# Queries and keys of the even layer as three pairs of seven block products, on rows scaled once

### Which function is being tuned?

```python
def rmsnorm(x, g):
    return x * rsqrt(mean(x * x, axis=-1) + EPS) * g

def even_layer(x, g_norm, w_in, conv_w, b_if, g_head, w_pool, s_pool, w_out):
    p = rmsnorm(x, g_norm) @ w_in                  # 256 x 1024 by 1024 x (7 * 1024 + 8)
    q, k, v, o, z_a, gates, u, z_b = split(p)      # each 1024 wide, gates 8
    qk = silu(causal_conv(concat([q, k]), conv_w)) # 4 taps along the positions
    h = mlstm_chunkwise(qk[..., :1024], qk[..., 1024:], v, gates + b_if)
    y_a = rmsnorm(sigmoid(o) * h, g_head) * silu(z_a)
    y_b = (multiscale_pool(u) @ w_pool) * s_pool * silu(z_b)
    return x + concat([y_a, y_b]) @ w_out
```

### What was edited?

Units 0 and 1 are made as before. The six others become three pairs, each of seven products of a 128-column half of x's turned rows with half a unit of weights, in place of eight such products' worth of work. For it VectorE makes four sums of weights for each pair (`mix_qk`, 128 x 1024 each), and five folds that add the products up out of PSUM (`fold_qk`, 128 x 256 each); ScalarE makes two copies of 256 columns for each pair. x's turned rows are scaled by the norms into `xs` (two passes of 128 x 1024), and the four sums of rows are made of `xs` before the first pair; all further projections read `xs`, and ScalarE's copies carry no scale any more. The last quarter of unit 1 stands behind the spreading of the norms. In the embedding step ScalarE squares x before it keeps the last two quarters of it. Convolutions move: those of units 6 and 7 stand behind the gates on VectorE, and the second silu stands on ScalarE behind the last copies of the values, with a load of the logarithm's table after it.

```diff
@@ embed_tensor / embed_scalar
-        for c in (2, 3):
-            for s in range(2):
-                part(s, c)
+        for s in range(2):
+            part(s, 2)
+        self.last_chunk = lambda s: part(s, 3)
...
-        keep(2)
+        A.preload_act_table_set("natural_log_exp_and_others")
         square(0)
         square(1)
-        keep(3)
-        A.preload_act_table_set("natural_log_exp_and_others")
+        keep(2)
         square(2)
         square(3)
+        keep(3)
@@ even
+QK_ORDER = (1, 7, 2, 6, 5)
+        self.xs = self.yt[:, KT:2 * KT, :]
+        g.qk_slots, g.qk_banks = ((2, 3), (0, 1), (2, 3)), ((2, 3, 4, 6), (5, 7, 0, 1))
@@ even_tensor
+        self.last_chunk(0)
+        M.wait_ge(*g.diag_made(1))
+        for t in range(NT):
+            q = M.matmul(bank(5, P, t * P), c["ones"], g.diag[:, t], start=True, stop=True, skip_group_check=True)
+        q.then_inc(*g.r_spread.up())
+        self.last_chunk(1)
...
+            def product(into, x, w, more=False):
                 for n in range(2):
-                    for k in range(KT):
-                        q = M.matmul(bank(s, T, T * n), self.slots[:, s, k, n * P:(n + 1) * P],
-                                     self.xe[:, k, :], start=(k == 0), stop=(k == KT - 1), skip_group_check=True)
+                    for k in range(HK):
+                        q = M.matmul(into[:, n * P:(n + 1) * P], w[:, k, n * P:(n + 1) * P], x[:, k, :],
+                                     start=(n == 0 and k == 0 and not more), stop=(k == HK - 1), skip_group_check=True)
...
+            if j == 0:
+                M.wait_ge(*g.xs_made(2))
...
+            else:
+                M.wait_ge(*g.qk_folds(5))
+                M.wait_ge(*g.qk_low(1))
+            product(first, xs[:, 0:HK, 0:P], one[:, 0:HK]).then_inc(*g.qk_products.up())
+            M.wait_ge(*g.rows_made(1))
+            M.wait_ge(*g.qk_mix(4 * j + 3))
+            product(fourth, rows[:, 2], two[:, 0:HK]).then_inc(*g.qk_products.up())
+            M.wait_ge(*g.qk_first(j + 1))
+            product(first, xs[:, HK:KT, 0:P], one[:, HK:KT], more=True).then_inc(*g.qk_products.up())
+            M.wait_ge(*g.rows_made(3))
+            product(second, rows[:, 1], t2).then_inc(*g.qk_products.up())
+            product(third, rows[:, 0], t1).then_inc(*g.qk_products.up())
+            M.wait_ge(*g.qk_mix(4 * j + 4))
+            M.wait_ge(*g.qk_folds(5 * j + 2))
+            product(fourth, xs[:, HK:KT, P:2 * P], t4, more=True).then_inc(*self.multiplied[a].up())
+            M.wait_ge(*g.qk_in[j][1])
+            M.wait_ge(*g.rows_made(4))
+            M.wait_ge(*g.qk_folds(5 * j + 3))
+            product(third, rows[:, 3], two[:, HK:KT], more=True).then_inc(*self.multiplied[b].up())
@@ even_scalar
+        silu(0)
         A.wait_ge(*g.projected[0])
         for t in range(NT):
-            q = A.activation(g.gt[:, t], bank(5 * t, 2 * AH, UC), ACT.Copy, scale=r[:, t:t + 1])
+            q = A.activation(g.gt[:, t], bank(5 * t, 2 * AH, UC), ACT.Copy)
...
             q.then_inc(*g.kept.up())
+        silu(1)
+        A.preload_act_table_set("natural_log_exp_and_others")
         A.wait_ge(*g.a_rows(1))
@@ even_vector, the new order
+        mix_qk(0, 1)
+        mix_qk(0, 2)
         V.wait_ge(*self.squared(2 * 4))
...
+        mix_qk(0, 3)
         V.wait_ge(*g.st_exp(1))
...
+        mix_qk(0, 4)
...
         V.wait_ge(*g.rrow_kept(1))
+        for k in range(0, KT, HK):
+            V.tensor_tensor(xs[:, k:k + HK], xe[:, k:k + HK], g.rrow[:, :].unsqueeze(1).to_broadcast([P, HK, T]),
+                            ALU.mult).then_inc(*g.xs_made.up())
...
+        raw_rows(0)
+        raw_rows(1)
+        convolve(0, (0, 1))
+        for n in range(3):
+            fold_qk(0, n)
+        convolve(0, (2, 3))
+        fold_qk(0, 3)
+        mix_qk(1, 1)
+        fold_qk(0, 4)
+        for n in (2, 3, 4):
+            mix_qk(1, n)
+        convolve(1)
+        for n in range(3):
+            fold_qk(1, n)
+        convolve(2, (0, 1))
+        fold_qk(1, 3)
+        fold_qk(1, 4)
+        for n in (1, 2, 3, 4):
+            mix_qk(2, n)
+        convolve(2, (2, 3))
+        convolve(3)
+        for n in range(5):
+            fold_qk(2, n)
+        convolve(4)
+        convolve(5)
         V.wait_ge(*g.gates_kept(1))
...
         V.scalar_tensor_tensor(g.lf[:, :, :], fg, 0.0, g.l2[:, :, :], ALU.min, ALU.subtract).then_inc(*g.lf_made.up())
-        HK, xe, mixed = KT // 2, self.xe, g.rows_mixed
...
+        convolve(6)
+        convolve(7)
```

More of the change, by code:

```diff
@@ L2582, in embed @@
         g.sg = self.norm2.gated_sums
+        g.squares = self.arena[:, 3072:3072 + 8 * UC].rearrange("p (c t n) -> p c t n", c=4, t=NT)
         g.gates = new("ACT", "gates_made")
@@ L2666, in embed_tensor @@
         part(1, 1)
-        for c in (2, 3):
-            for s in range(2):
-                part(s, c)
-        self.first_units = [self.multiplied[s].last() for s in range(2)]
+        for s in range(2):
+            part(s, 2)
+        self.last_chunk = lambda s: part(s, 3)
     def turn_raw(self, c):
@@ L2705, in square @@
             for t in range(NT):
-                A.activation(g.sg[:, c, t], self.x[:, t, c * UC:(c + 1) * UC], ACT.Square,
+                A.activation(g.squares[:, c, t], self.x[:, t, c * UC:(c + 1) * UC], ACT.Square,
                              accum_out=self.rms[:, 4 * t + c:4 * t + c + 1]).then_inc(*self.squared.up())
@@ L2765, in even @@
         g.qk, g.pj = al("qk", [P, 16, T]), al("pj", [P, 5, NT, D])
-        g.raw, g.cws = al("raw", [P, 8, T + 3]), al("cws", [P, 8, 4])
+        g.raw, g.cws = al("raw", [P, 8, T + 3]), al("cws", [P, 16, 4])
         g.gt = al("gt", [P, NT, 2 * AH])
@@ L2781, in even @@
         g.u1, g.u2, g.u3 = (g.pT[:, n, :] for n in range(3))
+        self.xs = self.yt[:, KT:2 * KT, :]
+        lines = [g.pj[:, n].rearrange("p t n -> p (t n)") for n in range(1, 5)]
+        parts = [quarter(lines[n][:, b * HK * UC:(b + 1) * HK * UC]) for n in range(3) for b in range(2)]
+        g.qk_mixes = (parts[0:3], parts[3:6])
+        g.qk_sums = [[lines[3][:, (3 * b + n) * UC:(3 * b + n + 1) * UC] for n in range(3)] for b in range(2)]
+        g.qk_slots, g.qk_banks = ((2, 3), (0, 1), (2, 3)), ((2, 3, 4, 6), (5, 7, 0, 1))
+        g.xs_made, g.qk_mix, g.qk_folds = (new("DVE", n) for n in ("rows_scaled", "qk_weights_mixed", "qk_folded"))
+        g.qk_products, g.qk_first, g.qk_low = new("PE", "qk_products"), new("ACT", "qk_first_kept"), new("ACT", "qk_low_kept")
+        g.qk_of = lambda j, n: g.qk_products(5 * j + QK_ORDER.index(n) + 1)
         quarters = lambda a: a.rearrange("p (s k i) -> p s k i", s=4, k=HK)
@@ L2845, in even_tensor @@
         M, c, bank = self.nc.tensor, self.c, self.bank
[L2846 to L2859, removed]
-                for n in range(2):
-                    for k in range(KT):
-                        q = M.matmul(bank(s, T, T * n), self.slots[:, s, k, n * P:(n + 1) * P],
-                                     self.xe[:, k, :], start=(k == 0), stop=(k == KT - 1), skip_group_check=True)
-                q.then_inc(*self.multiplied[s].up())
-                g.qk_done.append(self.multiplied[s].last())
@@ L2866, in even_tensor, with qk_pair @@
-        M.wait_ge(*g.raw_made(8))
+        HK, xs = KT // 2, self.xs
+        self.last_chunk(0)
[4 more added lines that the diff above has]
+        self.last_chunk(1)
+        g.qk_done = [self.multiplied[s].last() for s in range(2)]
+        g.qk_in, g.qk_pair_done = [], []
+        def qk_pair(j):
+            a, b = g.qk_slots[j]
+            first, second, third, fourth = (bank(n, T) for n in g.qk_banks[j % 2])
+            t1, t2, t4 = g.qk_mixes[j % 2]
+            one, two, rows = self.slots[:, a], self.slots[:, b], g.rows_mixed
+            def product(into, x, w, more=False):
+                for n in range(2):
+                    for k in range(HK):
+                        q = M.matmul(into[:, n * P:(n + 1) * P], w[:, k, n * P:(n + 1) * P], x[:, k, :],
+                                     start=(n == 0 and k == 0 and not more), stop=(k == HK - 1), skip_group_check=True)
+                return q
+            g.qk_in.append([self.landing(s) for s in (a, b)])
+            M.wait_ge(*g.qk_in[j][0])
+            if j == 0:
+                M.wait_ge(*g.xs_made(2))
+            elif j == 1:
+                M.wait_ge(*g.rrow_kept(1))
+                M.wait_ge(*g.raw_made(2))
+            else:
[17 more added lines that the diff above has]
+            product(third, rows[:, 3], two[:, HK:KT], more=True).then_inc(*self.multiplied[b].up())
+            g.qk_pair_done.append([self.multiplied[s].last() for s in (a, b)])
@@ L2867, in even_tensor @@
+        for j in range(3):
+            qk_pair(j)
+        M.wait_ge(*g.qk_folds(10))
+        M.wait_ge(*g.qk_low(2))
         M.wait_ge(*g.values_in(1))
-        M.wait_ge(*g.rrow_kept(1))
         for t in range(NT):
             for k in range(KT):
```

(122 more changed lines are left out.)

### What does the profiler show before the change?

One profiled execution on the slowest core, in us unless ns is written; L12 is line 12 of the kernel. 1 busy time (PEld: TensorE's weight loads), 2 busy tenths in 40 slices (PEclk: granted clock), 3 DMA queues, 4 the chain that ended last, 5 costly groups with the idle time before them and its releaser, 6 DMA issues.

```text
span 1021.2 us, 21534 instructions
## 1 busy us (share of the span) xinstructions
PE 971.0 (95%) x9161; PEld 757.6 (74%) x9161; DVE 532.2 (52%) x1140; ACT 327.0 (32%) x862; POOL 52.4 (5%) x81
## 2 busy tenths in 40 slices
PE   9999999999999999799776899999999999999999
PEld 6888888888888784345322588888888988877787
DVE  3865866866868233111100594535655365185675
ACT  3455456446545222001000223023121331233550
POOL 1111011011000000000000000000000000024000
PEclk9999999999999999899988999999999999999999
DMA  8214214135146998999999935342455444552221
GB/s 342 87 64 138 94 64 174 58 119 188 50 177 264 421 373 331 426 432 427 433 429 413 412 138 188 140 151 82 166 170 184 163 166 164 170 203 82 83 83 42
DMA packets 33620, 211.59 MB, mean 207 GB/s; under 512 B 4384, under 2 KB 8928, under 8 KB 15088
## 3 DMA queue, kind: packets, MB, share of 16 engines
q1 hardware_dynamic: 33520, 210.16, 53.5%
HBM read 209.03 MB, written 1.11 MB: 206 GB/s over the span
## 4 chain that ended last, share of the span: by engine, by line
PE 82%; DMA 6%; SPq 5%; DVE 3%; issue 2%; ACT 1%; DVEq 0%; ACTq 0%
PE ps L551 11%; PE ps L3084 9%; PE ps L577 5%; PE ps L2984 5%; SPq L1885 4%; PE ps L2862 4%; DMA xt<-in_wu 4%; PE ps L3649 3%; PE ps L3618 3%; PE ps L1994 3%; PE ps L3747 2%; PE ps L957 2%; PE ps L793 2%; PE ps L3124 2%; PE ps L599 2%
## 5 line engine op out<-in xcount | busy, mean ns | idle before, releaser
L551 PE MATMUL ps<-xt,slots 128*128 128x256 f32 x512 | 122.3, 384 | 0.0
L551 PEld LDWEIGHTS ps<-xt,slots 128*128 128x128 f32 x512 | 94.0, 190 | 12.6 <-issue 0.4
L1287 DVE SCALAR_TENSOR_TENSOR arena<-arena 128x256 f32<-128x256 f32 x128 | 56.1, 498 | 0.0
L1994 PE MATMUL ps<-arena 128*32 128x512 f32 x224 | 45.8, 623 | 7.0 <-DMA arena<-in_w 6.1
L2334 DVE TENSOR_TENSOR arena<-arena,ps 128x256 f32<-128x256 f32 x8 | 3.4, 422 | 88.0 <-ACT arena L2124 88.0
L4150 POOL TENSOR_TENSOR arena<-arena 128x512 f32<-128x512 f32 (+1 forms) x8 | 17.8, 2261 | 604.4 <-DVE arena L3958 604.4
L1994 PE MATMUL ps<-slots,arena 128*32 128x512 f32 x192 | 45.1, 614 | 3.2 <-DMA xt<-in_wu 3.2
L2862 PE MATMUL ps<-yt,slots 128*128 128x256 f32 x192 | 41.6, 379 | 0.0
L2862 PEld LDWEIGHTS ps<-yt,slots 128*128 128x128 f32 x192 | 36.5, 190 | 4.8
L2124 ACT ACTIVATE arena<-ps 128x256 f32<-128x256 f32 x8 | 3.1, 384 | 111.8 <-PE ps L1994 111.8
L957 PE MATMUL ps<-slots,yt 128*128 128x256 f32 x128 | 30.0, 393 | 2.1 <-DMA slots<-in_wu 2.1
(11 more groups left out here) (563 smaller groups left out, 2063.0 us busy)
## 6 DMA issues: line engine op xcount, KB each, us to landing
slots<-in_wu SPq DMA_DIRECT2D x91, 1024.0 KB, 5.4
arena<-in_wu SPq DMA_DIRECT2D x20, 1024.0 KB, 13.7
arena<-in_w SPq DMA_DIRECT2D x5, 4096.0 KB, 29.7
slots<-in_w SPq DMA_DIRECT2D x8, 2048.0 KB, 34.8
extra<-in_w SPq DMA_DIRECT2D x2, 4096.0 KB, 30.2
yt<-in_w SPq DMA_DIRECT2D x3, 2048.0 KB, 31.3
extra<-in_wu SPq DMA_DIRECT2D x4, 1024.0 KB, 19.6
xt<-in_wu SPq DMA_DIRECT2D x4, 1024.0 KB, 31.8
```

The source lines that it names most:

```text
L551: q = M.matmul(bank(b, T), self.slots[:, s, k, n * P:(n + 1) * P], self.xt[:, k, :], start=(k == 0), stop=(k == KT - 1))
L1287: q = V.scalar_tensor_tensor(g.cn[:, s], src, w, g.cn[:, s], ALU.mult, ALU.add)
L1994: q = M.matmul(self.ps[r, 2, :], g.xg[:, half * (KT // 2) + k, r], self.flat(slots[e])[:, k * 512:(k + 1) * 512], start=(half == 0 and k = ...
```

### How fast was the old version?

| | before |
|---|---|
| median of three runs | 1021.44 us |
| the profiled execution's own time, and its span | 1022.56 us, 1021.2 us |
| TensorE matmul busy | 971.0 us (95%) |
| VectorE busy | 532.2 us (52%) |
| ScalarE busy | 327.0 us (32%) |
| mean granted TensorE clock | 0.988 |
| chain that ended last, by engine | PE 82%, DMA 6%, SPq 5%, DVE 3% |

### Faster or slower?

Run time stayed within half a per cent, up by 0.49%.

With the change the kernel took 1026.38 us (median of ten runs, 1024.02 to 1028.95) against 1021.23 us before (ten runs, 1020.14 to 1023.45): a ratio of 1.0049, 95% interval 1.004 to 1.0057. It is slower, by about 5 us.

The account below looks back on a forecast made before the run. TensorE was taken to set the time around the change. 1021.4 us plus 0.9 for queries and keys and 3.2 for the silu gave 1025.5; the forecast was 1025.3 us, range 1020.8 to 1029.0.

Parts of the forecast that it names:

- The wait of 0.8 us ahead of the values: TensorE's old wait ahead of the first values unit, for the last rescaling; claimed to go, saving 0.8 us.
- The queries and keys end 0.7 to 1.1 us later: End of the query and key products: new waits of 5.5 us against 4.8 us saved; 0.9 us in the sum.
- the silu's part: Ahead of the scores: second silu behind ScalarE's last copies of values, delaying the first rows' masked weights; about 3.2 us net.
- waits of 5.5 us: New TensorE waits in queries and keys: about 1.6 us for scaled rows, 1.3 and 2.6 for third sums of weights.
- a saving of 4.8: TensorE time in queries and keys: 4.0 us from three pairs of narrower products, 0.8 from a wait that goes.
- If VectorE's sums finish in time: Not-slower case: sums ready before TensorE asks, waits of 1.3 and 2.6 us go; 1021.4 us; within 0.2% had chance 0.15.
- its own sum of 1025.5: Whole kernel: 1021.4 us before, plus 0.9 for queries and keys, plus 3.2 for the silu.

### Why was the prediction right, and where its sizes were off?

The main cause of the measured 5 us: TensorE stands still for 5.6 us for results that VectorE and ScalarE could have made earlier, 3.4 us for sums of weights queued behind the folding of the pair before, and 2.2 us for a silu queued behind the copies of the last values unit. A further wait of 1.3 us, for the scaled rows, is in all the kernels with the change. Against these 6.9 us the change saves 4.3, 3.5 of products and 0.8 of an old wait. With those sums and that silu moved ahead in their engines' order, the work being the same, the kernel with the seven products took 1017.78 us, 0.9964 of the kernel before (0.9952 to 0.9976), where it had taken 1026.38 us. That is more than the 5.6 us of the waits: in the profiled executions the stretch from the embedding's last wait to the product behind the attention weights became 9.4 us shorter (116.45 to 107.04), 3.3 of which were a low clock behind the two longest waits.

- *A record of half the columns costs half, so three pairs save 4.0 us of TensorE time.* The mechanism was right, the size a little too large: without stops between them the three pairs took 37.99 us where the six units had taken 41.46, a saving of 3.5 us; 113 ns a record, not 111.
- *The wait of 0.8 us ahead of the values goes.* It did.
- *TensorE waits about 1.6 us for the scaled rows, then 1.3 and 2.6 us for the third sum of weights of the second and third pair.* It waited 1.3, 1.1 and 2.3 us. The mechanism was right. It was read from the order in the diff and two durations of the trace before, a fold of 0.42 and a sum of 1.22 us; the trace after has both unchanged. The Trainium skill, "VectorE: DVE Perf Modes", section "The TRN2 errata", gives (N + 151)/0.96 ns for a float32 sum of N elements a partition; by estimate from it 1,224 ns for 1,024, and this case's 1.22 us agrees.
- *TensorE waits about 2.5 us for the silu ahead of the scores.* It waited 2.2 us: ScalarE's copies without a scale took 0.66 us and not 0.84. The 1.28 us of a table load were priced right: the load began 0.02 us behind the copies and the silu 0.02 us behind the load. The Trainium skill, "ScalarE: Activation LUTs", section "What ACT_TABLE_LOAD costs", adds a drain of about 1.38 us to each switch; the trace shows none here, and the measurement decides.
- *The queries and keys end 0.7 to 1.1 us later, and the silu's part is 3.2 us, in sum 4.1.* Where the clock stayed up, the first was right: from the embedding's last wait the values began 0.7 us later than before in two executions (66.05 and 66.12 us behind it, in place of 65.39). Two errors nearly cancel in it: waits of 5.5 us were forecast and 4.7 found, a saving of 4.8 and 4.3 found. The silu's part was priced too high: from there the product behind the attention weights came 2.4 us later in three executions (47.23 to 47.24 us, in place of 44.83). In sum that is 3.1 us and not 4.1. What the prediction put at nothing is the work behind the waits: it let TensorE resume at full speed. In the changed kernel's profiled execution it ran at a mean granted clock of 0.67 over 5.2 us behind the wait of 2.35 us, and at 0.68 over 5.4 us behind that of 2.2 us; against executions in which the clock stayed up behind the same waits (10.96 against 12.59 us of products, 3.72 against 5.41 us of scores) this cost 1.6 and 1.7 us. So the two parts were 2.35 and 3.88 us there, 6.23 in sum.
- *If VectorE's sums finish in time, the time is 1021.4 us.* With only the sums moved ahead it was 1020.63 us, ratio 0.999 (0.998 to 1.0): right in direction and nearly in size.

So the direction was right for the reason given: the waits outweigh the saving. That the forecast of 1025.3 us (0.2 under its own sum of 1025.5, without a reason given) came within 1.1 us of the median is partly luck, since it priced the silu 0.8 us too high and the low clock at nothing. How much of the median is the clock stays open: it fell behind three of the five unfilled waits of 2.2 to 2.4 us in the profiled executions, and with products that nobody reads put into both of those waits the time came down by only about 0.6 us (ratio 1.0043, 1.0027 to 1.0058, in place of 1.0049), which is within the uncertainty. The waits and savings that the traces show come to about 3 us of the measured 5; the other 2 fit the low clock, but are not shown to be it.

### What carries over to other kernels?

When products are split so that fewer of them are needed, price first what the other engines must deliver before each product, in the order in which their queues hold it: here 3.5 us were saved and 6.9 us were waited for, with VectorE busy for 54% of the span. VectorE and ScalarE worked through their operations in the order of the program, so one whose inputs had long been ready still came late behind one that waits: the silu's operands were complete at 684.5 us and it began at 699.33. Put what the bounding engine needs next ahead of what only empties the last step. A change that looks like a loss can be a gain with its order mended: two reorderings turned 1.0049 into 0.9964.

### What did the hardware show that was not expected?

The granted clock of TensorE after a short wait is not the same in each execution. In the stretch from 600 to 725 us it was 0.67, 0.68 and 0.65 for about 5 us in three cases behind unfilled waits of 2.2 to 2.4 us and 1.00 in two, with the same instructions around them; behind waits of 1.1, 1.3 and 1.8 us it was 1.00 in every window looked at.

That a wait has to be as long as 2.2 us does not follow. The part ahead, which the change leaves alone, shows the fall behind shorter ones, and in the kernel before as well. There TensorE waits 2.08 to 2.32 us for weights ahead of twelve products; in the kernel before and in the changed one (start us, us, engine, line, operation; idle before):

```profile
344.84 4.19 PE L957 MATMUL ps<-slots,yt 128*128 128x256 f32 x12 [2.08 <-DMA slots<-in_wu]
344.31 2.83 PE L958 MATMUL ps<-slots,yt 128*128 128x256 f32 x12 [2.08 <-DMA slots<-in_wu]
```

From 346 to 350 us the clock was 0.53 and 0.61 in the first and 1.00 in the second. Of the seven kernels it fell there in three, and these are the three that reached the stretch last (603.58, 603.83 and 603.86 us). Behind a wait of 1.67 or 1.68 us at about 394 us, 32 products took 3.84 us in four kernels and 5.47 in three. A fall costs 1.4 to 1.7 us where it happens. Not each shows in the end: from the wait at 394 us to the stretch it is 208.2 to 208.7 us, with the fall or without. So one execution of either kernel is poor evidence for a difference of this size. The kernel before, too, ranged over 4.4 us in 26 runs (1019.66 to 1024.1), the changed one over 4.9 us in ten (1024.02 to 1028.95).

The Trainium skill, "TensorE: Matmul & The Clock Gate", section "What's actually happening", names two levels, 1.2 and 2.4 GHz, and calls the number of products that run at the low one at a kernel's start "run-variable". The rows above agree, and show the same behind waits within a kernel: no mean in them lies under 0.5, and equal waits led to either level.
